# First-half choices taken tile by tile, one-hot groups issued beside the second half's combining, gathers and dense loop moved behind the groups

**Profile.** One profiled execution on the slowest core, in us unless ns is written; L12 is line 12 of the kernel. 1 busy time (PEld: TensorE's weight loads), 2 busy tenths in 40 slices (PEclk: granted clock), 3 DMA queues, 4 the chain that ended last, 5 costly groups with the idle time before them and its releaser, 6 DMA issues. The chain is left out here.

```text
span 4331.6 us, 43998 instructions
## 1 busy us (share of the span) xinstructions
PE 3828.7 (88%) x16016; PEld 2836.8 (65%) x16016; DVE 2677.1 (62%) x5272; ACT 911.4 (21%) x1953; POOL 1476.8 (34%) x1456
## 2 busy tenths in 40 slices
PE   8889999967999999994798899999669999999937
PEld 7647788856766666651685478788557666666516
DVE  4865116568567666777658651175685676667775
ACT  2252202146200000000123522021461000000001
POOL 6102000023355455556370020000243555555663
PEclk9899999989999999997898999999899999999968
DMA  3001233358899999999620102333589999999996
GB/s 101 30 32 37 84 136 119 125 191 285 338 391 399 405 391 410 375 410 401 252 80 30 39 30 94 126 127 133 192 292 348 388 402 404 391 410 374 409 384 258
DMA packets 300550, 1063.83 MB, mean 246 GB/s; under 512 B 41648, under 2 KB 75056, under 8 KB 274992
## 3 DMA queue, kind: packets, MB, share of 16 engines
q0 software_dynamic: 147456, 536.94, 32.2%
q1 hardware_dynamic: 119312, 488.44, 29.6%
q10 hardware_dynamic: 33568, 35.65, 2.3%
HBM read 1025.27 MB, written 35.65 MB: 245 GB/s over the span
## 5 line engine op out<-in xcount | busy, mean ns | idle before, releaser
L2022 POOL DMA_INDIRECT u_rows<-in_peer_u,idx_all x512 | 659.1, 1287 | 1654.8 <-DVEq L1925 933.5
L1629 PE MATMUL bank<-v_tile,shared 128*128 128x512 f32 x2048 | 904.5, 596 | 15.3 <-DVE shared L1972 15.2
L1945 DVE SCALAR_TENSOR_TENSOR x<-v_rows,act_w,x 128x1024 f32<-128x1024 f32 x512 | 657.7, 1285 | 210.8 <-DMA v_rows<-in_peer_v,idx_all 180.7
L2022 POOL DMA_INDIRECT v_rows<-in_peer_v,idx_all x512 | 582.3, 1137 | 456.1 <-DVE x L1945 340.9
L1629 PEld LDWEIGHTS bank<-v_tile,shared 128*128 128x128 f32 x2048 | 391.5, 191 | 466.9 <-issue 443.0
L1933 DVE CUSTOM_DVE_ANT_0 u_rows<-u_rows,h 128x1024 f32<-128x1024 f32 x512 | 606.4, 1224 | 103.3 <-DMA u_rows<-in_peer_u,idx_all 102.2
L1617 PE MATMUL bank<-hT,bT 128*128 128x256 f32 x2048 | 452.5, 379 | 0.0
L1617 PEld LDWEIGHTS bank<-hT,bT 128*128 128x128 f32 x2048 | 388.4, 190 | 72.0 <-issue 22.0
L1520 PE MATMUL bank<-hT,ring 128*128 128x256 f32 x1536 | 340.9, 383 | 14.2 <-PEq L150 14.2
L1520 PEld LDWEIGHTS bank<-hT,ring 128*128 128x128 f32 x1536 | 293.5, 192 | 56.5 <-issue 15.8
L1799 ACT ACTIVATE shared<-bank 128x512 f32<-128x512 f32 x128 | 76.2, 595 | 1023.4 <-PE bank L1629 948.7
(11 more groups left out here) (356 smaller groups left out, 5143.9 us busy)
## 6 DMA issues: line engine op xcount, KB each, us to landing
v_tile<-in_peer_v SPq DMA_DIRECT2D x256, 512.0 KB, 7.1
ring<-in_w_in_panels SPq DMA_DIRECT2D x76, 1024.0 KB, 4.8
bT<-in_peer_ut SPq DMA_DIRECT2D x128, 512.0 KB, 7.5
ring<-in_peer_w_query SPq DMA_DIRECT2D x32, 1024.0 KB, 4.9
aT<-in_peer_ut SPq DMA_DIRECT2D x64, 512.0 KB, 6.7
sT<-in_peer_ut SPq DMA_DIRECT2D x64, 512.0 KB, 7.1
gates<-dense_gates SPq DMA_DIRECT2D x32, 1024.0 KB, 10.6
ring<-in_ple_w_gate SPq DMA_DIRECT2D x24, 1024.0 KB, 7.9
```

The source lines that it names most:

```text
L1629: ins = mm(acc[t][part][:, :], act_pair[p % AHEAD][:, at:at + P], v_tile[:, e % DENSE, part * 512:part * 512 + 512], start=(e == 0), stop= ...
L1945: stt(out=m.x[:, 2 + t, :], in0=vr[:, n % RINGS, :], scalar=act_w[:, p % 4, i:i + 1], in1=m.x[:, 2 + t, :], op0=ALU.mult, op1=ALU.add).the ...
L2022: nc.gpsimd.indirect_dma_start(out=rows[:, n % RINGS, :], out_offset=None, in_=table, in_offset=bass.IndirectOffsetOnAxis(ap=idx_all[:, t, ...
```

**Old kernel.**

| | us |
|---|---|
| median of 3 runs | 4346.35 (4344.3 to 4350.4) |
| the profiled execution's own time | 4333.4 |
| its span | 4331.6 |
| TensorE busy (share of the span) | 3828.7 (88%) |
| VectorE busy | 2677.1 (62%) |
| ScalarE busy | 911.4 (21%) |
| GpSimd busy | 1476.8 (34%) |
| L1604 matmuls of the one-hot groups whose left side lies in gain_ffn (64 of the 128 groups of both layers) | 92.5 |

**Task.**

```python
x = x + (g_a * y_a + g_b * y_b + g_c * y_c) @ w_out          # combining
hf = rms_norm(x, norm_ffn)
qry = (hf @ w_query).reshape(tokens, 8, 2, 128)              # 8 heads
s1, s2 = qry[:, :, 0] @ keys1.T, qry[:, :, 1] @ keys2.T      # 128 scores each
v1, i1 = top_k(s1, 16); v2, i2 = top_k(s2, 16)
top_s, pos = top_k(v1[..., :, None] + v2[..., None, :], 16)  # of 256 candidates
idx = take(i1 * 128 + i2, pos); gate = softmax(top_s)
act = gelu(einsum('td,thkd->thk', hf, expert_u[idx]))
x = x + einsum('thk,thkd->td', gate * act, expert_v[idx])
x = x + sigmoid(rms_norm(x, ple_norm) @ ple_w_gate) * (pe @ ple_w)
```

**Modification.**

- The first half's choices are made one tile at a time: eight for its first tile right behind the eight queries and scores, then eight for its second tile beside the second half's combining. A choice now works on `tiles`, one or both. All eight heads' scores are kept, in the rows tile of u.
- The slots are turned per tile. 32 groups stand beside the combining's first 16 steps (two after every half of a second-tile choice), 8 before its last 4 steps, 2 before the second half's norm, 4 after it, 6 before that half's first choice and the last 12 after it. Their operands lie in the rows tile of v.
- No chunk and no pre stands among the groups: all 12 first pre's follow them, and then the dense loop begins with chunk 0 and spans chunks 0 to 49 (before: 8 to 57). GpSimd fetches five rows of u after the first choice of the second half, and waits for the last group before anything more.
- The embedding's steps are spread over the last 14 chunks.

The diff, cut where the choice only replaces `range(2)` by `tiles`:

```diff
@@ -1313,14 +1314,12 @@
 DENSE = 4
 PAIRS_ALL = KEYS // 2
 AHEAD = 12
-EARLY = 6
 STORE_T = 32
 BLOCKS = HALF_T // STORE_T
 OCT = 8
 OCT_PAIRS = OCT // 2
 QUADS = HALF_T // 4
-HOT_CHUNKS = 8
-DENSE_END = 58
+DENSE_END = 50
 
 
 def tail_order():
@@ -1333,19 +1332,27 @@
         steps.append(some + [("out", half, n) for n in range(4)])
     order = steps[0] + [("norm", 0), ("query", 0, 0)]
     second = iter(steps[1])
+    quads = iter(range(QUADS))
+    groups = lambda n: [("hot", q) for q in islice(quads, n)]
+    first = lambda t, head: [("choose", head, (t,), part) for part in range(4)]
     for head in range(PEER_HEADS):
         if head + 1 < PEER_HEADS:
             order.append(("query", 0, head + 1))
         order.append(("score", 0, head))
-        order += [("choose", head, part) for part in (0, 1)]
+        order += first(0, head)
+    order.append(("slots", 0))
+    for head in range(PEER_HEADS):
         order.append(next(second))
-        order += [("choose", head, part) for part in (2, 3)]
-        if head >= 2:
-            order.append(next(second))
-    order += list(second)
-    order += [("norm", 1), ("query", 1, 0), ("query", 1, 1), ("score", 1, 0)]
-    order += [("choose", PEER_HEADS, part) for part in range(4)]
-    order += [("score", 1, 1), ("slots",)]
+        order += first(1, head)[0:2] + groups(2)
+        order.append(next(second))
+        order += first(1, head)[2:4] + groups(2)
+    order.append(("slots", 1))
+    for _ in range(4):
+        order += groups(2)
+        order.append(next(second))
+    order += groups(2) + [("norm", 1)] + groups(4) + [("query", 1, 0), ("query", 1, 1), ("score", 1, 0)] + groups(6)
+    order += [("choose", PEER_HEADS, (0, 1), part) for part in range(4)] + groups(QUADS)
+    order += [("score", 1, 1), ("hot", QUADS)] + [("pre", p) for p in range(AHEAD)]
     beside = {}
     for head in range(2, PEER_HEADS):
         at = HEAD_CHUNKS * (head - 1) - (4 if head == PEER_HEADS - 1 else 0)
...
@@ -1356,25 +1363,14 @@
         out = beside.pop(c, []) + [("chunk", c)]
         head = c // HEAD_CHUNKS + 1
         if c % HEAD_CHUNKS < 4 and head < PEER_HEADS - 1:
-            out.append(("choose", PEER_HEADS + head, c % HEAD_CHUNKS))
+            out.append(("choose", PEER_HEADS + head, (0, 1), c % HEAD_CHUNKS))
         if c % HEAD_CHUNKS >= 4 and head == PEER_HEADS - 2:
-            out.append(("choose", CHOICES - 1, c % HEAD_CHUNKS - 4))
+            out.append(("choose", CHOICES - 1, (0, 1), c % HEAD_CHUNKS - 4))
         return out
 
-    pairs = 0
-    for q in range(QUADS):
-        order.append(("hot", q))
-        if q % (QUADS // HOT_CHUNKS) == QUADS // HOT_CHUNKS - 1:
-            order += chunk(q // (QUADS // HOT_CHUNKS))
-        if q % 10 == 9 and pairs < EARLY:
-            order.append(("pre", pairs))
-            pairs += 1
-    order.append(("hot", QUADS))
-    for p in range(pairs, AHEAD):
-        order.append(("pre", p))
     done = 0
-    for c in range(HOT_CHUNKS, CHUNKS + 2):
-        goal = min(PAIRS_ALL, -(-(c - HOT_CHUNKS + 1) * PAIRS_ALL // (DENSE_END - HOT_CHUNKS)))
+    for c in range(CHUNKS + 2):
+        goal = min(PAIRS_ALL, -(-(c + 1) * PAIRS_ALL // DENSE_END))
         for p in range(done, goal):
             if p + AHEAD <= PAIRS_ALL:
                 order.append(("pre", p + AHEAD))
@@ -1385,14 +1381,14 @@
             order += [("add",), ("embed", 0)]
         if c == DENSE_END + 1:
             order.append(("turn", 0))
-        for unit in range(2):
-            at = DENSE_END + 2 + 3 * unit
-            if at <= c < at + 2:
-                order += [("embedded", unit, n) for n in (2 * (c - at), 2 * (c - at) + 1)]
-        if c == DENSE_END + 3:
+        if DENSE_END + 2 <= c < DENSE_END + 6:
+            order.append(("embedded", 0, c - DENSE_END - 2))
+        if c == DENSE_END + 8:
             order.append(("embed", 1))
-        if c == DENSE_END + 4:
+        if c == DENSE_END + 9:
             order.append(("turn", 1))
+        if DENSE_END + 10 <= c < DENSE_END + 14:
+            order.append(("embedded", 1, c - DENSE_END - 10))
     order += [("embed", 2), ("turn", 2)] + [("embedded", 2, n) for n in range(4)]
     return order
...
@@ -1455,13 +1451,15 @@
         ple_h = flat[:, 2 * D:4 * D].rearrange("p (t d) -> p t d", t=2)
         ple_hT = comb
         act_pair = [shared[:, k, :] for k in range(AHEAD)]
-        left = [a.rearrange("p (t n) -> p t n", t=4) for a in (gain[:, 0:512], gain[:, 512:1024], shared[:, 6, :], shared[:, 7, :])]
-        right = [shared[:, 8 + k, :].rearrange("p (t n) -> p t n", t=4) for k in range(4)]
+        left = [vr[:, k, 0:512].rearrange("p (t n) -> p t n", t=4) for k in range(4)]
+        right = [vr[:, k, 512:1024].rearrange("p (t n) -> p t n", t=4) for k in range(4)]
+        first_scores = u[:, 0:4, :].rearrange("p a d -> p (a d)").rearrange("p (h t a k) -> p h t a k", h=PEER_HEADS, t=2, a=2)
+        listed = lambda half, head: scores[:, head % 4] if half else first_scores[:, head]
         pT = m.bT[:, 0:2, :]
         w_ple = [a[:, :, :].rearrange("p k n -> p (k n)") for a in (m.aT, m.sT)]
         pre_w = [a.rearrange("p k n -> p (k n)").rearrange("p (k c) -> p k c", k=KD)
                  for a in (m.aT[:, :, :], m.sT[:, :, :], m.bT[:, 0:2, :], m.bT[:, 2:4, :])]
-        dsel = v_tile[:, :, :].rearrange("p a d -> p (a d)")[:, 0:6 * P].rearrange("p (a t n) -> p a t n", a=3, t=2)
+        dsel = vr[:, 4, 0:6 * P].rearrange("p (a t n) -> p a t n", a=3, t=2)
         staging = [a[:, :, :].rearrange("p a d -> p (a d)").rearrange("p (e t) -> p e t", t=STORE_T) for a in (v_tile, gates)]
         dram = io.gates[layer]
         pre_in = s.pre_in0, s.pre_in1, s.pre_in2, s.pre_in3
@@ -1486,6 +1484,8 @@
             if what[0] == "embedded":
                 sources.append((io.ple_w_gate[layer, what[2]], KD, PANEL))
         panels = Panels(m, s, sources, early=RING)
+        turns = [(what[1], what[2]) for what in order if what[0] == "choose" and what[3] == 0]
+        exps = {turn: sum(len(tiles) for _, tiles in turns[:n + 1]) for n, turn in enumerate(turns)}
         gate_count, out_count, turned_count, query_count, score_count, ple_count, sig_count = ({} for _ in range(7))
 
         jobs = [(t, head) for head in range(PEER_HEADS - 2) for t in range(2)]
@@ -1586,12 +1586,11 @@
                                  start=True, stop=True)
                 ins.then_inc(s.act_filled, 1)
 
-            def slots():
-                pe.wait_ge(s.dsel_ready, PEER_HEADS)
-                for t in range(2):
-                    for a in range(3):
-                        ins = nc.tensor.transpose(m.banks[4 + t][:, a * P:(a + 1) * P], dsel[:, a, t, :], m.c("ident"))
-                    ins.then_inc(s.slots_turned, 1)
+            def slots(t):
+                pe.wait_ge(s.dsel_ready, PEER_HEADS * (t + 1))
+                for a in range(3):
+                    ins = nc.tensor.transpose(m.banks[4 + t][:, a * P:(a + 1) * P], dsel[:, a, t, :], m.c("ident"))
+                ins.then_inc(s.slots_turned, 1)
 
             def hot(q):
                 if q == QUADS:
@@ -1701,7 +1700,7 @@
                     sp.dma_start(v_tile[:, e % DENSE, :], io.peer_v[layer, e * P:(e + 1) * P, :]).then_inc(v_in[e % DENSE], 16)
 
             def add():
-                sp.wait_ge(s.hot_filled, QUADS)
+                sp.wait_ge(s.h_ready, NT)
                 sp.dma_start(gain[:, :], io.ple_norm[bass.ds(layer, 1), :].partition_broadcast(P).rearrange("p l d -> p (l d)")).then_inc(s.p_in, 16)
                 sp.wait_ge(s.pre_done, KEYS)
                 sp.dma_start(pT, weight(io.p, layer, 0, 2, 0, T)).then_inc(s.p_in, 16)
...
@@ -1747,16 +1746,14 @@
             def score(half, head):
                 if half and head >= 4:
                     act.wait_ge(s.selected, head - 3)
-                elif half or head >= 4:
-                    act.wait_ge(s.dsel_ready, head + 5 if half else head - 3)
                 bank = banks.take()
-                f(scores[:, head % 4].rearrange("p t a k -> p (t a k)"), bank[:, :], ACT.Copy).then_inc(s.act_read, 1)
+                f(listed(half, head).rearrange("p t a k -> p (t a k)"), bank[:, :], ACT.Copy).then_inc(s.act_read, 1)
...
@@ -1951,8 +1954,8 @@
             def hot(q):
                 if q == QUADS:
                     return
-                if q == 0:
-                    v.wait_ge(s.slots_here, 2)
+                if q % 32 == 0:
+                    v.wait_ge(s.slots_here, q // 32 + 1)
                 if q >= 4:
                     v.wait_ge(s.hot_filled, q - 3)
                 at = q % 32 * 4
@@ -2026,6 +2029,7 @@
 
             for n in range(RINGS):
                 fetch(n, s.u_free, u, tables[0], m.u_landed)
+            pool.wait_ge(s.hot_filled, QUADS)
             for n in range(RINGS):
                 fetch(n, s.v_free, vr, tables[1], m.v_landed)
             for c in range(CHUNKS + 1):
```

(75 more changed lines are left out.)

**Effect.** Run time went up by 8.6%.

| | before | after |
|---|---|---|
| median | 4348.32 us (4344.3 to 4350.4) | 4724.0 us (4722.25 to 4724.43) |
| ratio | | 1.0861, 95% interval 1.0848 to 1.0874 |
| span of the profiled execution | 4331.6 us | 4722.2 us |
| TensorE busy | 88% | 83% |
| mean transfer rate | 246 GB/s | 225 GB/s |

The change costs 376 us, 188 per layer. The windows of the changed kernel's first layer answer to the earlier trace rows; the columns are the same. The stretches are cut where the last product of the combining is added, where the first row is fetched, where the last group ends, where the first gates product runs, and at the end of the dense loop.

The account below looks back on a forecast made before the run. Gathers and dense loop, needing transfers and TensorE together, were taken as the bound; 130 us in the combining and about 20 around the norm delay gathers, layer ending near 2216 instead of 2166, +100 us over two layers: 4445 us, range 4340 to 4530.

Parts of the forecast that it names:

- The direction: Whole kernel: gathers, needing transfers and TensorE together with the dense loop, start later; slower given 0.80, faster 0.16.
- The combining: Stretch of 238 us before the change: 42 groups entering it were to add 130 us per layer.
- Waits behind mixes: Combining: TensorE stands at a group while VectorE finishes mix, choice parts and comparison, about 11 us, four times.
- Behind the output products: Combining: TensorE waits for a group's operands after each output product, 4 us, four times.
- At the two turns of the slots: Combining: TensorE waits at the two slot turns, 20 us together.
- Waits behind the gates: Combining: the sum of added times held no term for waits after gate products.
- The groups' own work: Combining: 42 groups at an estimated 1.2 us of TensorE each, 50 us.
- The clock: Combining: no term for a lower TensorE clock was in the forecast.
- Norm, first queries and the groups around them: Behind the combining: these groups add about 20 us, so gathers start near 1070 us instead of 920.
- The start of the dense loop: Transfers run at 393 to 400 GB/s from about 1085 us; chunks end near 2190 instead of 2141.
- The volume: Transfers remaining from about 1085 us: some 439 MB less stores, about 1105 us at 393 to 400 GB/s.
- the first v rows: After the groups that come ahead of them: v rows start near 1096 us.

**Why the direction was right and the size wrong.**

**Main cause.** The change makes the kernel 376 us slower, 188 per layer, because the gathers, sharing the transfers with the dense loop, set the end of a layer, and the change puts off their start. In the first layer the first gathered chunk starts 311 us later, at 1241 instead of 930 us; until then the transfers move 92 GB/s in the combining and 70 to 217 GB/s behind it. From the first chunk to the layer's last sum it then takes 118 us less than before (1117.5 against 1235.9), as no one-hot group stands there any more, and 193 us stay lost.

The larger part of the loss comes from the place of the 42 one-hot groups beside the combining: with them moved behind it and nothing else changed the kernel took 4520 us instead of 4724, and with TensorE alone taking them one step later 4496. A second part comes from the 12 pairs that now stand ahead of the first chunk: with four chunks put among them the kernel took 4612 us. Each measured on its own, the first and the third of these edits give 204 + 112 = 316 of the 376 us; that they add was not tried in one kernel. The choices by tile lengthen the combining by 22 us per layer even without groups in it; that this makes up 44 us more is an estimate that no run shows.

**The direction: right, for the stated reason.** The prediction argued that the gathers with the dense loop's transfers set the end, so what counts is when the gathers begin. It held. The transfers moved 388 GB/s in the changed dense loop. Four chunks put into the 83 us behind the groups, where the transfers had moved 217 GB/s, took 55 us off the layer's end and only 10 off the end of TensorE's dense loop.

**The combining: the waits behind the gates were put at nothing.** The prediction added up what the groups cost TensorE in the combining and had 130 us more per layer; the same stretch measured 425 against 234 us, 191 more.
- Waits behind mixes: forecast 11 us four times, measured 10.69 us four times. Behind the output products: forecast 4 us, measured 2.7 to 3.6. At the two turns of the slots: forecast 20 in all, measured 20.2 and 3.9.
- Waits behind the gates: forecast none, and this step failed. The forecast had no wait behind a gate product, as if the groups' operands were ready there. But ScalarE reads the new gate product before it scales them, and behind the second of the three gate products the choice ahead of the comparison also waits for ScalarE's exponential, which stands behind the same reading. TensorE stood 3.2 and 0.9 to 1.2, then 5.0, then 1.9 and 0.5 us behind the three gates of a pair of columns, some 11 us, four times: 45 us. With TensorE taking the groups one step later, its waits for groups in the combining fell from 100 to 22.8 us.
- The groups' own work: forecast 1.2 us each, measured 68.2 us for the 40 groups in the stretch, 1.7 us each. Two groups took 3.6 us behind a wait of 5 us and 1.95 us where TensorE, taking them one step later, did not wait.
- The clock: forecast none. The granted clock of the stretch was 0.84 instead of 0.97, and the combining's own gate and mix products took 132.4 instead of 122.7 us for the same 544 instructions, the output products 30.5 instead of 27.9. That is 12 us. Behind a wait of 10.7 us the granted clock was 0.50, the lower of the two levels (1.2 of 2.4 GHz); it was 1.00 in the mix that follows three gates:

```profile
807.00:812.00 5.00, 4.27 (x18) 4.18 (x19) 4.83 (x21) 2.92 (x9) 0.00 (x0) 0.50 0.00 0
858.00:866.00 8.00, 7.78 (x37) 6.49 (x35) 1.49 (x3) 1.88 (x2) 0.00 (x0) 1.00 0.00 0
```

By the Trainium skill, TensorE: Matmul & The Clock Gate, section "Part 1: The HAM clock gate (the "warmup" mystery)", the throttled state is the default and activity releases it; the trace agrees, with 0.50 in the first of these rows and 1.00 in the second.

Taken as measured these terms, less the 13 us that TensorE had waited at mixes and output products in the kernel before, come to 188 of the 191 us.

**Norm, first queries and the groups around them: right.** From the end of the combining to the first fetched row of u the prediction had about 60 us, and 60 were measured; the last 12 groups took 24 us, where 26 were forecast. These groups, behind no step of TensorE, run at 2 us each.

**The start of the dense loop: missed altogether, and the larger of the two misses.** The prediction let the transfers run at 393 to 400 GB/s from about the last group on, which put the end of the chunks 1094 us behind it. The volume was right, 439 MB forecast and 437 measured (82 us at 217 GB/s, 872 at 388, 220 at 368). The rate was not: the chunks ended 1174 us behind the last group (1157 to 2331), 80 more. In the first 82 us VectorE waits for the gates. Its wait in the changed kernel, SyncE's issue of their load, and the same wait in the kernel before:

```profile
DVE shared L1975 <- DMA gates<-dense_gates: 88.2, 1, 88.2
1233.27 0.83 SPq L1696 DMA_DIRECT2D gates<-dense_gates  x2
DVE shared L1972 <- DMA gates<-dense_gates: 41.5, 1, 41.5
```

The first chunk stands behind the reading of 12 pairs of activations on ScalarE, and on VectorE behind a gates product whose load SyncE issues at 1233 us only. The kernel before has the same wait at half the length, behind 6 pairs, so it could have been read there. The gates' load alone was not the cause: issued early, it brought nothing and cost 20 us (4744 us), because ScalarE's order still held the chunk 55 us. With four chunks put among the 12 pairs the transfers moved 394 GB/s in this stretch, and the chunks ended 55 us sooner. That is 55 of the 80 us; no run shows what the other 25 are, though the tail's 368 GB/s lies below the forecast rate too.

The two misses are 61 us per layer ahead of the last group (the first v rows forecast near 1096, the last group ended at 1157) and 80 us behind it, 282 us in two layers; 4445 + 282 = 4727 against 4724 measured.

**What the change gave back.** Between the combining and the last group stand 84 us instead of 232, 148 less, with 42 groups fewer there and no chunk among them. It is spent again: 82 instead of 40 us up to the first gates product, with 12 pairs instead of 6 ahead of it; a loop of 872 instead of 849 us; and a tail of 220 instead of 137 us, since 64 chunks instead of 56 follow the groups. That is 42 + 23 + 83 = 148 us, so everything behind the combining takes 1286 us in both kernels.

**What to carry to other kernels.**

Work fits beside an engine's main stream if its inputs are finished a step earlier. Where each filler's chain passed through what the main stream had just produced, even on another engine and by order alone, it cost its latency and not its work: 4.2 us a group here, against 1.7 behind the combining and about 1 us of TensorE's own work at the full clock. Issuing the groups one step later on the waiting engine alone recovered 228 us with no other change. Where transfers set the end, ask of every engine's queue what stands ahead of the first item that keeps them busy: here SyncE's queue unlocked alone cost 20 us, and moving the chunks in all queues gave back 112.

**What the runs showed of the hardware.**

A TensorE that waits often pays twice: 16 matmuls of two groups took 3.64 us behind a 4.96 us wait and 1.95 us without one, and the granted clock of the combining went from 0.84 to 0.91 when TensorE's waits for groups fell from 100 to 22.8 us.
